# Who makes the lower weight parts in a two-layer PEER kernel: 192 of 256 key and value blocks of each layer go from GpSimd to VectorE, and the token gates run one group ahead on TensorE

## The diff under test

The lower parts of key blocks 64 to 127 and of all 128 value blocks of each layer are made by VectorE (a new `rest` in its program, the same operation on the same buffers with the same waits). GpSimd keeps those of key blocks 0 to 63 and of every other weight. In V0 the order within VectorE's program becomes `one_hots(j+1)`, `gate_group(j)`, `chunk_rest(j+1)`, `rest(v, j+1)`. On TensorE `token_gates(j+1)` now stands ahead of `down(j)` in V0, as it already did ahead of `hidden` in K1.

```diff
--- before.py
+++ after.py
@@ -523,13 +523,13 @@
             rests("even_qk", 36)
             gain(0, dram["norm_mix"][1], "mix0")
             rests("peer_q0", 16)
-            rests("peer_u0", 2 * NK)
+            rests("peer_u0", HALF)
             gain(1, dram["norm_ffn"][1], "ffn0")
             rests("odd_in", 32)
             gain(0, dram["ln_in_g"], "mix1")
             rests("peer_q1", 16)
             gain(1, dram["ln_in_b"], "ffn1")
-            rests("peer_u1", 2 * NK)
+            rests("peer_u1", HALF)
 
             pool.wait_ge(w_used, BASE["peer_v1"] + NK - RING)
             pool.dma_start(final_gain, dram["final_norm"].partition_broadcast(P)).then_inc(final_in, 16)
@@ -787,13 +787,18 @@
                     hidden(0, HALF + j)
 
                 acc_free()
+                token_gates(0, 0, 1)
                 for j in range(RING):
-                    token_gates(0, j, 1)
+                    token_gates(0, j + 1, 1)
                     down(0, j, first=(j == 0))
-                with pe.Fori(1, HALF // RING) as i:
+                with pe.Fori(1, HALF // RING - 1) as i:
                     for j in range(RING):
-                        token_gates(i, j, 1)
+                        token_gates(i, j + 1, 1)
                         down(i, j)
+                for j in range(HALF - RING, HALF):
+                    if j + 1 < HALF:
+                        token_gates(0, j + 1, 1)
+                    down(0, j)
                 with pe.Fori(HALF // RING, NK // RING - 1) as i:
                     for j in range(RING):
                         down(i, j)
@@ -1559,6 +1564,16 @@
                     if g < PARTS - 1:
                         link(dve.tensor_tensor(gate_f, gate_f, hk[:, 2 + g, :], ALU.subtract))
 
+                u, v = f"peer_u{layer}", f"peer_v{layer}"
+
+                def rest(name, b, i=0):
+
+                    g, s = BASE[name] + b, SPLIT[name] + b
+                    dve.wait_ge(hi_ready, s + 1 + RING * i)
+                    dve.wait_ge(w_used, SPLIT_BLOCKS[s - PAIR] + 1 + RING * i)
+                    dve.tensor_tensor(wlo[:, s % PAIR, :], ring[:, g % RING, :], whi[:, s % PAIR, :].bitcast(F32), ALU.subtract)\
+                        .then_inc(lo_ready[s % PAIR], 1)
+
                 def chunk_rest(n, i):
 
                     dve.wait_ge(hh_ready, layer * NK + n + 1 + RING * i)
@@ -1588,23 +1603,42 @@
                             .then_inc(gated, 1)
 
                     one_hots(0)
-                    dve.wait_ge(fm_out, FMBASE[f"peer_u{layer}"] + (half + 1) * HALF)
-                    with dve.Fori(0, HALF // RING - 1) as i:
-                        for j in range(RING):
-                            one_hots(j + 1, i)
-                            if half == 1:
-                                chunk_rest(j, i)
-                            gate_group(j, i)
-                    for j in range(HALF - RING, HALF):
-                        if j + 1 < HALF:
-                            one_hots(j + 1)
-                        if half == 1:
-                            chunk_rest(j, 0)
-                        gate_group(j)
+                    if half == 0:
+                        rest(u, HALF)
+                    dve.wait_ge(fm_out, FMBASE[u] + (half + 1) * HALF)
+                    if half == 0:
+                        with dve.Fori(0, HALF // RING - 1) as i:
+                            for j in range(RING):
+                                one_hots(j + 1, i)
+                                gate_group(j, i)
+                                rest(u, HALF + 1 + j, i)
+                        for j in range(HALF - RING, HALF):
+                            if j + 1 < HALF:
+                                one_hots(j + 1)
+                            gate_group(j)
+                            if j + 1 < HALF:
+                                rest(u, HALF + 1 + j)
+                        rest(v, 0)
+                    else:
+                        chunk_rest(0, 0)
+                        with dve.Fori(0, HALF // RING - 1) as i:
+                            for j in range(RING):
+                                one_hots(j + 1, i)
+                                gate_group(j, i)
+                                chunk_rest(j + 1, i)
+                                rest(v, j + 1, i)
+                        for j in range(HALF - RING, HALF):
+                            if j + 1 < HALF:
+                                one_hots(j + 1)
+                            gate_group(j)
+                            if j + 1 < HALF:
+                                chunk_rest(j + 1, 0)
+                                rest(v, j + 1)
                     chain[0] += HALF
                 with dve.Fori(HALF // RING, NK // RING) as i:
                     for j in range(RING):
                         chunk_rest(j, i)
+                        rest(v, j, i)
                 acc_uses[0] = 6 + 2 * layer
                 return add_acc(1.0, 2 * [BASE[f"peer_v{layer}"] + NK])
```

## What the kernel has to compute

```python
def peer(xn, w_q, sub_keys, u, v):       # t: 256 tokens x 1024
    q = (t @ w_q).reshape(n_tok, 8, 2, 128)
    sc = einsum('thpd,hpnd->thpn', q, sub_keys)
    s1, i1 = top_k(sc[:, :, 0], 16); s2, i2 = top_k(sc[:, :, 1], 16)
    ...                                  # the 16 best of the 256 sums a head
    eidx = i1 * 128 + i2                 # an expert out of 16384
    gate = softmax(top_s)
    hid = gelu(einsum('td,thkd->thk', t, u[eidx]))
    return einsum('thk,thkd->td', gate * hid, v[eidx])
```

## Baseline

| | |
|---|---|
| device time, median of 3 runs | 3266.08 us (3265.84 to 3266.89) |
| the profiled execution: its span, first to last instruction | 3265.0 us |
| its mean granted TensorE clock | 0.951 |
| TensorE busy | 3029.1 us, 93% |
| GpSimd busy | 2136.7 us, 65% |
| VectorE busy | 1948.2 us, 60% |
| ScalarE busy | 1286.5 us, 39% |
| K1, V0, V1 of layer 0 | 230.25, 233.63 and 198.26 us |
| K1, V0, V1 of layer 1 | 231.49, 236.42 and 200.45 us |

### One profiled run, no edit

The page is one execution under the profiler, slowest core; times in us unless marked ns, Lnnn a source line. Parts: engine busy times, 40 slices in busy tenths (PEclk is TensorE's granted clock), DMA queues, the critical chain, the costliest instruction groups (busy, mean ns, idle before and its releaser), DMA issues. The chain is left out here.

```text
span 3265.0 us, 61411 instructions
## 1 busy us (share of the span) xinstructions
PE 3029.1 (93%) x21410; PEld 2710.7 (83%) x21410; DVE 1948.2 (60%) x2864; ACT 1286.5 (39%) x1734; POOL 2136.7 (65%) x887
## 2 busy tenths in 40 slices
PE   8889999999999889999999998978889899999996
PEld 7689999988877789999997776758688689999994
DVE  2429667778867673956777887765663642222224
ACT  3335544433344434554443334434400133333332
POOL 6469866666677676986666667756201368888883
PEclk9899999999999999999999999989678899999998
DMA  5245544444445454554444444544100345555553
GB/s 199 90 155 174 174 144 145 142 136 148 144 163 169 148 171 152 174 173 140 143 141 136 145 144 161 167 163 155 52 14 27 129 136 180 174 179 174 175 178 103
DMA packets 129783, 474.73 MB, mean 145 GB/s; under 512 B 14576, under 2 KB 14720, under 8 KB 129440
## 3 DMA queue, kind: packets, MB, share of 16 engines
q1 hardware_dynamic: 126864, 461.95, 44.1%
q0 software_dynamic: 2544, 11.41, 0.9%
q10 hardware_dynamic: 288, 0.17, 0.0%
HBM read 472.42 MB, written 1.05 MB: 145 GB/s over the span
## 5 line engine op out<-in xcount | busy, mean ns | idle before, releaser
L496 POOL TENSOR_TENSOR wlo<-ring,whi 128x1024 fp32r<-128x1024 f32 x863 | 2125.9, 2466 | 1106.2 <-ACT whi L1085 869.7
L1085 ACT ACTIVATE whi<-ring 128x1024 fp32r<-128x1024 f32 x863 | 918.3, 1064 | 1762.1 <-PE prod L599 612.6
L598 PE MATMUL prod<-xh,whi 128*128 128x256 f32 x3960 | 1000.1, 289 | 25.0 <-ACT gains L1075 9.8
L599 PE MATMUL prod<-xl,whi 128*128 128x256 f32 x3960 | 985.9, 286 | 0.0
L598 PEld LDWEIGHTS prod<-xh,whi 128*128 128x128 f32 x3960 | 773.5, 195 | 31.3 <-DVEq L1385 10.1
L599 PEld LDWEIGHTS prod<-xl,whi 128*128 128x128 f32 x3960 | 771.8, 195 | 1.7 <-issue 0.5
L603 PE MATMUL prod<-xh,wlo 128*128 128x256 f32 x3960 | 560.7, 285 | 10.2 <-POOL wlo L496 10.2
L603 PEld LDWEIGHTS prod<-xh,wlo 128*128 128x128 f32 x3960 | 515.4, 194 | 12.1 <-POOL wlo L496 12.0
L1576 DVE TENSOR_TENSOR aux<-aux 128x256 bf16<-128x256 bf16 x256 | 410.6, 1604 | 44.4 <-ACT arena L1157 36.8
L1565 DVE TENSOR_TENSOR xl<-arena,xh 128x256 fp32r<-128x256 f32 x256 | 354.4, 1385 | 102.7 <-ACT xh L1183 102.7
L755 PE MATMUL acc<-whi,xh 128*128 128x512 f32 x1024 | 298.4, 413 | 39.1 <-DVE xl L1565 38.0
(11 more groups left out here) (289 smaller groups left out, 2702.5 us busy)
## 6 DMA issues: line engine op xcount, KB each, us to landing
ring<-in_peer_u SPq DMA_DIRECT2D x256, 512.0 KB, 3.5
ring<-in_peer_v SPq DMA_DIRECT2D x256, 512.0 KB, 3.5
ring<-in_exp_gate SPq DMA_DIRECT2D x64, 512.0 KB, 3.4
ring<-in_exp_up SPq DMA_DIRECT2D x64, 512.0 KB, 3.5
ring<-in_exp_down SPq DMA_DIRECT2D x64, 512.0 KB, 3.5
ring<-in_peer_q SPq DMA_DIRECT2D x32, 512.0 KB, 3.4
ring<-in_odd_in SPq DMA_DIRECT2D x24, 512.0 KB, 3.5
ring<-in_even_qk SPq DMA_DIRECT2D x16, 512.0 KB, 3.4
```

The lines of the kernel that those rows point to most:

```text
L496: pool.tensor_tensor(wlo[:, s % PAIR, :], ring[:, g % RING, :], whi[:, s % PAIR, :].bitcast(F32), ALU.subtract)\
L598: pe.matmul(dst, w[:, k * P:(k + 1) * P], xh[:, k, :], start=(k == 0), stop=False)
L599: mm = pe.matmul(dst, w[:, k * P:(k + 1) * P], xl[:, k, :], start=False, stop=False)
L1085: act.activation(whi[:, s % PAIR, :], ring[:, g % RING, :], ACT.Copy).then_inc(hi_ready, 1)
```

## A guess before measuring

V1 was bound by VectorE waiting behind GpSimd's subtraction and TensorE for VectorE; K1 and V0 were near TensorE's pace. 48.7 + 12.5 + 1.7 + 5.5 = 68.4 us less gave 3198 us, range 3188 to 3222.

## Timing with the edit

Run time went down by 2.2%.

| | before | after |
|---|---|---|
| device time, median (range), runs | 3266.16 us (3265.84 to 3266.89), 4 | 3195.25 us (3192.97 to 3197.40), 4 |
| ratio after / before, 95% interval | | 0.9782 (0.9768 to 0.9795) |
| profiled execution: span | 3265.0 us | 3195.6 us |

A forecast was written before the change was run, and what follows sets the result against it.

The forecast's parts named there:

- V1: Value blocks 64 to 127: TensorE's three passes set the pace at 2.73 us a block, saving 48.7 us over both layers.
- V0: Value blocks 0 to 63: 228.8 us a layer, saving 12.5 us in all (17.4 at 3.56, 6.2 at 3.65).
- start of V0: TensorE's idle before V0's first block shrinks by 0.84 us a layer, 1.7 us in all.
- start of K1: Before key block 64: 1.62 us less idle plus 1.13 from the full clock, 5.5 us in all; 3.2 if the clock falls.
- rival of a limit above 2.73: V1 limited by something else, first the loads at 192 GB/s; at 2.95 us a block, 3226 us; chance 0.10.
- The price r: VectorE's time for one subtraction of 1024 elements in K1, V0 and V1: 1.15 us, upper bound 3.39.
- The loop of V0: Chain through TensorE, ScalarE and VectorE from block j to j+2: 6.99 us, 3.50 a block against TensorE's 3.56.
- the 3.60 that was taken: V0's assumed pace in us a block, between bounds of 3.56 (two more register steps hide) and 3.65.
- the stall ahead of block 64: End of V0: 1.94 us of TensorE idle, to go because ScalarE may begin chunk 64 one block earlier.
- the loss of 1.13 us: K1's start: time the first passes behind the idle lost to the lower clock, 3.09 us against 1.96, to be recovered.
- the bound on r: K1: above 2.24 us a subtraction TensorE's cover is gone; each further 0.1 us costs 13 us.
- The slower side: A dearer subtraction on VectorE slows V0 and K1; turns at about 2.3 us, 3281 us at 2.39; chance 0.05.

The follow-up runs named there:

- kernel 3: The kernel before, with VectorE making the lower parts of value blocks 64 to 127 only and GpSimd stopping at block 63: 3212.93 us, ratio 0.9838.
- kernel 4: The changed kernel, plus one GpSimd subtraction of 1024 elements per V1 block whose result nobody reads: 3251.03 us, ratio 0.9954.
- kernel 6: The changed kernel, with VectorE doing the subtraction of each block twice in V1: 3197.01 us, ratio 0.9788.
- kernel 1: The changed kernel, but V0 in the old order (gates of a group right ahead of its block, xl ahead of the gate): 3190.41 us, ratio 0.9771.
- kernel 7: The changed kernel, but the lower parts of key blocks 64 to 127 (K1) stay on GpSimd: 3200.14 us, ratio 0.9799.
- kernel 5: The changed kernel, with VectorE doing the subtraction of each block twice in V0: 3264.75 us, ratio 0.9997.
- kernel 8: Kernel 1, with one-hots of groups 0 and 1 made before the last GELU wait and later ones two groups ahead: 3186.65 us, ratio 0.9755.

## Looking back

### Why the prediction was right

The forecast was 3198 us, the result is 3195.25. Its terms, each beside what the two profiled executions show:

| term | predicted | measured | from |
|---|---|---|---|
| V1 | 48.7 | 50.2 | windows: 24.0 + 26.2 |
| V0 | 12.5 | 13.6 | windows: 5.7 + 7.9 |
| start of V0 | 1.7 | 1.85 | last key block to V0: 7.00 to 6.12, 7.08 to 6.11 |
| start of K1 | 5.5 | 5.1 | first two intervals: 2.7 + 2.4 |
| sum | 68.4 | 70.8 | the spans differ by 69.4 |

The 1.4 us by which the terms exceed the difference of the spans lie outside these stages; runs of one kernel differ by more (4.4 us over the four of after).

- **What bounded V1.** That VectorE waited for GpSimd and TensorE for VectorE held in full: kernel 3 gets 50 us from V1 alone, kernel 4 makes the two V1 57 us longer with an operation that nobody needs, and kernel 6 shows that VectorE's own load in V1 is of no account. Three passes now set the pace at 2.72 us. The loads follow at 193 to 196 GB/s and ScalarE's rounding waits for none of them in V1, so the rival of a limit above 2.73 did not come about.
- **The price r.** 1.14 us from start to start, against 1.15. The prediction read one sentence of the Trainium skill (GPSIMD Engine Reference, Performance versus the Vector engine) by itself, as putting the price nearer to 2.39; the 384 instances of 1.22 us speak against that reading. The same section goes on to a table in which an addition of two float32 tensors takes 1.96 times as long on GpSimd, and 2.39 against 1.22 us here is that ratio.
- **The loop of V0.** It has the steps that the prediction gave it, and their sum is 7.14 us instead of 6.99: 0.28 instead of 0.20 to ScalarE, 0.13 instead of 0.06 from the one-hots to TensorE, 0.97 + 0.54 instead of 0.96 + 0.55 to `xl`, and 0.01 or 0.02 in other steps. The blocks have a mean of 3.56 and 3.57 us, 0.01 to 0.02 above the 3.55 that TensorE alone needs in kernel 1, so the two are level, as the prediction had them. It named a gate of V0 that waits for one-hots as a sign against it, and by the trace gates do wait, but for 0.01 or 0.02 us a block. That the V0 term came out near is in part luck: about 4 us of the gain are a pace below the 3.60 that was taken, and 3 us of it were lost in the two first blocks (below).
- **What the new order is worth.** Here the prediction was wrong. It credited the gates that run ahead with two blocks of 2.85 and 2.73 us at the end of V0 and with the removal of the stall ahead of block 64. The short last blocks are there (2.82 and 2.73), but kernel 1, without the new order, has a V0 that is 1.3 us shorter in layer 0 (its first block kept the full clock there, which is worth 1.6 us) and equal in layer 1, and it starts each V0 0.8 us earlier. All but 0.3 to 0.6 us of the stall goes with GpSimd's silence, as kernel 3 shows. What the order saves inside V0 (that rest, and one group of gates of 0.7 us, which now stands ahead of V0's start instead) its loop takes back at 0.01 to 0.02 us in each of some 60 blocks.
- **The clock at the starts.** In K1 the forecast (no lower clock) came true in layer 0 only. In layer 1 the gain comes all the same to 2.4 us, since before, too, had a slow second block there (7.50 + 5.93). That is luck: kernels 3 and 7, which start K1 as before does, have 4.64 and 4.78 us in that place, and beside them the gain is 1.1 and 1.2 us. The prediction also says that half of the 3.09 us of the earlier trace rows passed at the lower clock; the mean granted clock of that stretch is 0.60, so it was about four fifths, and the loss of 1.13 us, which comes from the times, stands. V0's first block took 5.15 us instead of 3.60 in both layers, which the prediction did not have, though the 2.08 us of V0's first pass in the earlier trace rows pointed to it; it is inside V0's windows, where it hid 3 us of the gain.
- **K1's pace.** 3.68 us a block, in before, after and kernel 7 alike. The prediction's 3.65 came from a window cut at VectorE's gates and divided by 63. With 3.68 the recovery at K1's start would be 1.11 instead of 1.13 us and the bound on r 2.27 instead of 2.24, so little hangs on it. That K1 gains nothing but at its start is what kernel 7 shows.
- **The slower side.** Its mechanism in V0 is real. The prediction put the turn at r of about 2.3, by V0 and K1 together; kernel 5 has r = 2.28 in V0 alone and no gain is left (ratio 0.9997), so the edge is nearer than it said (for V0 alone its sum turns at 2.46). What K1 would lose above 2.24 no run shows. GpSimd's own price for the operation, 2.39, was on the wrong side of the edge.

### What to carry to other kernels

An elementwise operation moved off GpSimd can be worth more than its own duration: here VectorE's two-input operations beside it stopped waiting, and that, not the faster subtraction, was worth 50 of 71 us. Before an operation is put into an engine's program, add up the loop that it joins, through all engines and back, and compare it with the pace of the engine that bounds the stage; here one place had 1.4 us to spare and another nothing. Two changes that come together are worth testing apart: one line gave three quarters of the gain, and the reordering that seemed to enable it gave nothing.

### What the runs showed of the hardware

- A VectorE operation of 256 elements that lasts 0.42 us alone lasted 2.11 us under a GpSimd operation of 2.48 us that started 0.65 us before it; in 125 such cases it ended 0.28 us after GpSimd's. The operation of 1024 elements behind it took its undisturbed 1.21 us.
- Idle times of TensorE between 1.28 and 1.61 us were followed by either clock. At K1's start in after, 1.28 us (layer 0) was followed by 2.4 GHz and 1.35 us (layer 1) by 1.2 GHz. At V0's start in kernel 1 the same 1.53 us was followed by 2.4 GHz in layer 0 and by 1.2 GHz in layer 1. In after 1.61 us was followed by 1.2 GHz both times, in kernel 8 0.59 and 0.60 us by 2.4 GHz both times. The lower clock made the block behind it 1.5 us longer; what decides between the layers was not found.
- Loads of 512 KB kept up 191 to 196 GB/s over 174 us, near the best slice of the page of before.
